# Output projection and feed-forward with their output columns dealt to halves and quarters of the partitions

## The diff under test

Nothing is added or left out in the reference's arithmetic; the sums of a row are made in other groups.

- **mix and gate** are computed apart for own and history tokens. Own tokens (`own_columns`): per unit two matmuls with the same 64 tokens stationary, over the first and the second half of the unit's columns, into partitions 0 to 63 and 64 to 127. History tokens (`early_columns`): 32 tokens stationary (the 2 that are needed and 30 more), four matmuls of 256 columns into the four quarters of the partitions. A token's row is now 512 columns on two halves, and 256 columns on four quarters: 768 in all (`ROW_COLS`).
- **val and down** use `own_columns` too, one unit at a time, so there are no partial sums: `fold`, `d_rows` and the adding matmuls go. Turning rows (`turned`) takes 128x128 transposes, half as many.
- **Order on PE**: the own columns of the attention's four units of mix come ahead of `yv` (before it was one whole unit); in gate own and history tokens alternate in groups of 4 units.
- **norm_rows** works on 128x768 (first) and 128x512 (second). Its statistics lie on several partitions, so each is completed by a small matmul (`row_sums`, jobs `st1` and `st2`): means and squares go to PE as 6 columns, come back by DVE, then POOL's power.
- ACT copies the turned gate to `gbuf` in two instructions; the convolution reads that.
- **Places**: 39 in the rings (`LATE_RAW` counts them; the change's name says 40), 35 units are issued ahead of `g` where 22 were. `SIZE` grows from 50000 to 53840, for which the buffer of POOL's own DMA queue shrinks and the load of `wiq` moves from POOL's to ACT's queue. Gains and the residual rows (`hx`) come in 22 small DMAs, issued early.
- POOL makes the constants of the small matmuls in 17 instructions, one after another, ahead of its first token shift.

```diff
+QUART = D // 4
+OWN_COLS = D // 2
+ROW_COLS = OWN_COLS + QUART
...
-    jobs += ["ym", "mix", "yv", "g", "h1T", "gate0", "val0", "gT0"]
+    jobs += ["ym", "mix", "yv", "g", "st1", "h1T", "h1H", "gate0", "val0", "gT0"]
...
-    return jobs + [f"vT{NB - 1}", "down", "fold"]
+    return jobs + [f"vT{NB - 1}", "down", "st2"]
...
             product(sp, f"z_{NJ - 1}")
             sp.dma_start(wgate, w_gate_up[0]).then_inc(s("w_gate"), 16)
+            sp.wait_ge(s("normed_vector"), len(VECTOR_TILES))
+            for b in range(2):
+                cols, rows = slice(OWN_COLS * b, OWN_COLS * (b + 1)), slice(OWN * b, OWN * (b + 1))
+                sp.dma_start(hx[rows, 0:OWN_COLS], h_own[HIST:WIN, cols]).then_inc(s("residual"), 16)
+                for k, v in enumerate((ln1_g, ln1_b, ln2_g, ln2_b)):
+                    sp.dma_start(gains[rows, k, :], v[:, cols].to_broadcast([OWN, OWN_COLS])).then_inc(s("gains"), 16)
...
+            load_units(RAW + RAW_PARTS + RAW_INV, RAW_LOW)
...
             load_units(EARLY_RAW, RAW_KEYS)
+            product(sp, "hy_2")
+            load_units(EARLY_RAW + RAW_KEYS, RAW_PAIR)
+            product(sp, "hy_3")
+            load_units(EARLY_RAW + RAW_KEYS + RAW_PAIR, RAW_PAIR)
+            product(sp, f"u_{OUT_PAIR}")
+            load_units(EARLY_RAW + RAW_KEYS + 2 * RAW_PAIR, RAW_BLOCKS)
+            product(sp, f"hy_{OUT_PAIR}")
+            load_units(EARLY_RAW + RAW_KEYS + 2 * RAW_PAIR + RAW_BLOCKS, RAW_TOK)
...
+            for v, x in ((half_mean, 0.0), (quarter_mean, 0.0), (flat(signs), 1.0), (flat(sums), LN_EPS)):
+                mean(pool.memset(v, x))
...
                 act.wait_ge(s("decayed"), NJ)
+                act.dma_start(wiq, w_iq[0].rearrange("(k p) n -> p k n", p=P)).then_inc(s("w_index"), 16)
                 A(relu[0:IDX, 1, :], aKi[0:IDX], ACT.Square).then_inc(s("key_squares"), 1)
...
+            def gate_tiles(b):
+                job, nf = f"gT{b}", UP_BLOCKS[b][1] // P
+                product(act, job)
+                v = slot(job)[:, 0:P * nf // 2].rearrange("p (i b t) -> p i b t", b=2, t=OWN)
+                A(gbuf[:, 0:nf, HIST:WIN].rearrange("p (b i) t -> p i b t", b=2), v, ACT.Copy)
...
-            evacuate("down", d_rows, slot("down")[:, :])
...
+                empties(V.scalar_tensor_tensor(hx[:, 0:cols], hx[:, 0:cols], ALPHA, slot(job)[:, 0:cols], ALU.mult, ALU.add), job)
                 evacuated(dve, job)
...
+                V.tensor_tensor(sums[:, 0:q, 3:6], signs[:, 0:q, :], sums[:, 0:q, 0:1].to_broadcast([P, q, 3]), ALU.mult).then_inc(s("row_sums"), 1)
+                product(dve, st)
+                v = banks(st, 6)[:, 0:q]
+                empties(V.tensor_copy(means[:, 0:q, :], v), st)
+                evacuated(dve, st)
+                then(V.tensor_tensor(means[:, 0:q, 3:6], means[:, 0:q, 3:6], means[:, 0:q, 3:6], ALU.mult))
+                V.tensor_reduce(row_var[:, 0:q], means[:, 0:q, 1:6], AX.X, ALU.add).then_inc(s("row_var"), 1)
...
+            def own_columns(job, k, a, n):
+                u, m = FIRST[job] + k, n // 2
+                arrived_unit(u)
+                for b in range(2):
+                    last = pe.matmul(slot(job)[OWN * b:OWN * (b + 1), 0:m], a, raw_weights(u)[:, m * b:m * (b + 1)],
+                                     start=u == FIRST[job], stop=u == LASTU[job])
+                return last
+
+            def early_columns(job, k, a, n):
+                u = FIRST[job] + k
+                for g in range(n // QUART):
+                    last = pe.matmul(slot(job)[BLK * g:BLK * (g + 1), 512:512 + QUART], a, raw_weights(u)[:, QUART * g:QUART * (g + 1)],
+                                     start=u == FIRST[job], stop=u == LASTU[job])
+                used(last, job, k)
...
-            mix(0)
+            for k in range(NJ):
+                mix_own(k)
             begin("yv")
...
-            for k in range(1, KT_D):
-                mix(k)
+            for k in range(NJ):
+                early_columns("mix", k, mix_in(k)[:, 0:BLK], D)
+            for k in range(NJ, KT_D):
+                mix_own(k)
+            for k in range(NJ, KT_D):
+                early_columns("mix", k, mix_in(k)[:, 0:BLK], D)
+
+            row_sums(0)
```

More of the change, by code:

```diff
@@ L258 @@
 N_PAR_DMA = 16
+N_MEAN = 17
 def head_rows(h):
@@ L1457, in _ @@
-            dve.wait_ge(s("gains"), 64)
-            norm_rows(TILES, "mix", 0, "mixed")
-            def tiles_of(job, n):
-                return slot(job)[:, :].rearrange("p (f t) -> p f t", t=P)[:, 0:n // P]
+                if q == 2:
+                    V.bn_stats(stats[:, 1, :], early)
+                then(V.bn_stats(stats[:, 0, :], own))
+                if q == 2:
+                    V.bn_aggr(sums[:, 1, 0:2], stats[:, 1, :])
+                then(V.bn_aggr(sums[:, 0, 0:2], stats[:, 0, :]))
@@ new lines, in norm_rows @@
+                center = V.scalar_tensor_tensor(own, own, means[:, 0, 0:1], gains[:, gain, :], ALU.subtract, ALU.mult)
+                if q == 2:
+                    center = V.scalar_tensor_tensor(early, early, means[:, 1, 0:1], gains_q[:, 0, :], ALU.subtract, ALU.mult)
+                then(center)
+                dve.wait_ge(s("row_rstd"), n + 1)
+                if q == 2:
+                    V.scalar_tensor_tensor(own, own, row_rstd[:, 0:1], gains[:, gain + 1, :], ALU.mult, ALU.add).then_inc(s("mixed"), 1)
+                    V.scalar_tensor_tensor(early, early, row_rstd[:, 1:2], gains_q[:, 1, :], ALU.mult, ALU.add).then_inc(s("mixed"), 1)
+                else:
+                    for half in (slice(0, QUART), slice(QUART, OWN_COLS)):
+                        V.scalar_tensor_tensor(own[:, half], own[:, half], row_rstd[:, 0:1], gains[:, gain + 1, half],
+                                               ALU.mult, ALU.add).then_inc(s("out_ready"), 1)
@@ L1495, in _ @@
             gated(NB - 1)
-            norm_rows(TILES + 1, "fold", 1, "out_ready")
+            norm_rows(1, "down", 2)
         @block.tensor
@@ L1593, in rows_by, with row_sums @@
                     last.then_inc(s("units_used"), 1)
-            def by_halves_of_rows(job, terms, n):
-                for first in range(0, len(terms), 2):
-                    pair = terms[first:first + 2]
-                    for u, ready, _ in pair:
-                        arrived, count = raw_arrival(u)
-                        pe.wait_ge(arrived, 16 * count)
-                        if ready:
-                            evacuated(pe, ready)
-                    blocks = range(0, n, 512)
-                    for c0 in blocks:
-                        cols = slice(c0, min(n, c0 + 512))
-                        for half, (u, _, a) in enumerate(pair):
-                            last = pe.matmul(slot(job)[OWN * half:OWN * (half + 1), cols], a, raw_weights(u)[:, cols],
-                                             start=first == 0, stop=first == len(terms) - 2)
-                            if c0 == blocks[-1] and u != LASTU[job]:
-                                last.then_inc(s("units_used"), 1)
+            def row_sums(n):
+                job = f"st{n + 1}"
+                begin(job)
+                pe.wait_ge(s("means_made"), N_MEAN)
+                pe.wait_ge(s("row_sums"), n + 1)
+                last = mm(slot(job)[:, 0:6], [(half_mean, sums[:, 0, :])])
+                if not n:
+                    last = mm(slot(job)[:, 512:518], [(quarter_mean, sums[:, 1, :])])
                 end_job(last, job)
```

231 lines of the change are left out of this document (145 added, 86 removed).

## The computation

```python
mix = jnp.concatenate([ya, yb], axis=-1) @ w_out[l]
h = layer_norm(ALPHA * h + mix, ln1_g[l], ln1_b[l])
up = h @ w_ffn_up                                   # 1024 x 5632
gate, val = up[..., :D_FF], up[..., D_FF:]
gate = causal_depthwise_conv(gate, conv_w) + conv_b  # width 3
ffn = (jax.nn.gelu(gate) * val) @ w_ffn_down         # 2816 x 1024
h = layer_norm(ALPHA * h + ffn, ln2_g[l], ln2_b[l])
return h[:, N_META:]
```

## The kernel as it stood

| | us |
|---|---|
| median of the 2 runs | 409.99 (408.44 to 411.53) |
| time of the profiled execution | 411.94 |
| its span, first to last instruction of the slowest core (7) | 410.1 |
| spans of cores 0 to 7 | 400.6, 404.7, 387.1, 406.3, 405.7, 386.1, 404.5, 410.1 |
| PE busy | 336.9 (82%) |
| DVE busy | 210.4 (51%) |
| ACT busy | 126.5 (31%) |
| POOL busy | 79.3 (19%) |

### Profiler output for the unedited kernel

How to read it: one execution, slowest core, us unless ns; L and a number is a source line. 1 busy time by engine, 2 the same in 40 slices (tenths; PEclk the granted TensorE clock), 3 DMA queues, 4 the chain that set the end, 5 groups by cost and what they waited for, 6 DMA issues and landing times.

```text
span 410.1 us, 7020 instructions; the slowest of 8 cores (386.1 to 410.1 us)
## 1 busy us (share of the span) xinstructions
PE 336.9 (82%) x2880; PEld 232.1 (57%) x2880; DVE 210.4 (51%) x361; ACT 126.5 (31%) x224; POOL 79.3 (19%) x134
## 2 busy tenths in 40 slices
PE   0139999989499999990597998999967999999981
PEld 0139999763199967750475787899412333445320
DVE  1889221599754497889989556231432021032105
ACT  1564444990223425540214462312200030111000
POOL 4678112014201388820000000000001000000001
PEclk9999999998969996996555899555895999999997
DMA  7952922005912202924500007500699999999000
GB/s 155 274 135 52 251 76 62 0 0 149 250 41 34 71 15 75 345 97 95 188 2 2 3 2 232 233 2 2 205 290 324 330 337 327 321 343 368 24 0 26
DMA packets 40147, 58.82 MB, mean 143 GB/s; under 512 B 13198, under 2 KB 26659, under 8 KB 40117
## 3 DMA queue, kind: packets, MB, share of 16 engines
q1 hardware_dynamic: 39605, 56.68, 44.4%
q10 hardware_dynamic: 368, 1.18, 1.3%
q0 software_dynamic: 144, 0.52, 0.3%
HBM read 56.92 MB, written 1.33 MB: 142 GB/s over the span
## 4 chain that ended last, share of the span: by engine, by line
PE 41%; issue 27%; DVE 17%; DMA 5%; ACT 4%; POOL 3%; POOLq 0%; SPq 0%; DVEq 0%
PE slot L1510 33%; PE slot L1589 4%; DMA w_raw<-w_in 3%; DMA xin<-x_rows 3%; DVE SC L1231 3%; DVE m L1228 2%; DVE Xi L1324 2%; PE slot L1709 2%; DVE ptmp L1322 2%; POOL h_tok L710 2%; PE slot L1623 2%; POOL mv L699 2%; DVE TOK L1352 1%; DVE kiT L1198 1%; DVE tKv L1208 1%
## 5 line engine op out<-in xcount | busy, mean ns | idle before, releaser
L699 POOL TENSOR_TENSOR mv<-mv,mhalf 128x1 f32<-128x1 f32 (+2 forms) x7 | 8.7, 1249 | 235.0 <-DVE mv L1110 235.0
L1510 PE MATMUL slot<-hT_hi,w_hi 128*128 128x264 f32 x176 | 52.8, 300 | 0.0
L1510 PE MATMUL slot<-hT_lo,w_hi 128*128 128x264 f32 x176 | 51.8, 295 | 0.0
L1510 PE MATMUL slot<-hT_hi,w_lo 128*128 128x264 f32 x176 | 51.8, 294 | 0.0
L1510 PEld LDWEIGHTS slot<-hT_hi,w_hi 128*128 128x128 f32 x176 | 35.1, 199 | 0.8 <-ACT csig L872 0.4
L1510 PEld LDWEIGHTS slot<-hT_lo,w_hi 128*128 128x128 f32 x176 | 35.1, 200 | 0.0
L1510 PEld LDWEIGHTS slot<-hT_hi,w_lo 128*128 128x128 f32 x176 | 35.1, 199 | 0.0
L1510 PE MATMUL slot<-TOK,N 32*32 32x64 f32 x352 | 21.5, 270 | 14.0 <-issue 10.3
L1543 PE MATMUL slot<-ident,h_tok 128*128 128x128 f32 (+1 forms) x32 | 7.2, 406 | 26.0 <-POOL h_tok L710 26.0
L1510 PEld LDWEIGHTS slot<-TOK,N 32*32 32x32 f32 x352 | 17.7, 141 | 15.3 <-issue 14.8
L487 DVE TENSOR_TENSOR w_lo<-w_raw,w_hi 128x1024 fp32r<-128x1024 f32 x9 | 12.8, 1418 | 19.9 <-ACT w_hi L834 19.8
(11 more groups left out here) (309 smaller groups left out, 770.6 us busy)
## 6 DMA issues: line engine op xcount, KB each, us to landing
w_raw<-w_in SPq DMA_DIRECT2D x11, 512.0 KB, 7.2
raw_keys<-w_ffn_up SPq DMA_DIRECT2D x9, 512.0 KB, 9.4
raw_keys<-w_ffn_up SPq DMA_DIRECT2D x9, 384.0 KB, 12.9
raw_pairs<-w_ffn_up SPq DMA_DIRECT2D x6, 512.0 KB, 10.7
raw_pairs<-w_ffn_down SPq DMA_DIRECT2D x6, 512.0 KB, 14.8
raw_parts<-w_ffn_down SPq DMA_DIRECT2D x6, 512.0 KB, 16.8
raw_parts<-w_ffn_up SPq DMA_DIRECT2D x5, 512.0 KB, 19.3
w_raw<-w_in SPq DMA_DIRECT2D x8, 256.0 KB, 2.9
```

The lines of the kernel that those rows point to most:

```text
L699: pool.tensor_tensor(mv[0:r, k, 3:4], mv[0:r, k, 2:3], mhalf[0:r, :], ALU.pow).then_inc(s("rstd"), 1)
L1510: last = pe.matmul(dst, a, b, start=n == 0, stop=n == len(pairs) - 1)
```

## A guess before measuring

PE's passes were taken to set the tail, with transfers running ahead. Gate -7.8, width changes +1.3, turning -4.0, mix +0.8, first norm +1.0 and end -2.9 sum to -11.6 us: from 409.99 to 398.4, range 391.5 to 406.

## On the chip

Faster: a run takes 3.1% less time than it did.

Over alternating executions of both on one chip the changed kernel takes 397.39 us median (395.14 to 410.42, 11 executions), the kernel before 408.75 (406.69 to 411.75, 10). Five of the 11 executions (404.76 to 410.42) were slow ones, with one to four cores at a lower granted clock, and the ratio leaves them out: it is 0.9685 with a 95% interval of 0.9647 to 0.9724, faster. The six others have a median of 396.74. Forecast were 398.4, from 391.5 to 406. The profiled execution of after took 395.28, with a span of 392.9 on core 7.

What follows compares the result with a forecast made beforehand.

Steps and rivals of the forecast that it cites:

- Gate and width changes: Gate blocks: history quarters side by side on four tiles save 7.8 us; nine added changes of tile width cost 1.3.
- Turning: Turning of rows in val and down: half as many tiles, by 128x128 transposes without adding, saves 4.0 us.
- Mix: Mix step up to DVE's row sum: added rounds, shorter passes behind y_in and a clock risk together cost 0.8 us.
- PE's clock rises before yv's load: Mix, ahead of yv: at full clock four more rounds of passes cost 1.7 us, so y_in comes 1.7 later.
- A gap of 2 us can cost the clock: Mix, PE waiting for y_in: the passes behind may run slower, bounds 0 and 2.7 us, taken as 1.5.
- First norm: From the row sum to gate0's first pass: 8.5 us instead of 7.6, so +1.0 us (0 to 2.5).
- End: From down's end to the last store: fold steps go, second norm is shorter, stores are more; -2.9 us (-3.6 to -2.0).
- At no cost: POOL's 17 constants, the wiq load and SP's 22 small DMAs cost nothing; wiq at worst 1 us, constants uncovered 2.
- the first: Gate and mix: quarters run two at a time, so gains are lost; about 409.5 us, no change; chance 0.07.
- Half clock in the up projection: The three gate stages: quartered passes bring the half clock, 27 us more, 426 us; chance 0.04.
- Waits for weights: Tail: PE waits for weight loads, so the end would be 403 us; chance 0.02.
- The clock ahead of the tail: Approach to the tail: extra half clock gives about 406 us (chance 0.06), all cores fast below 388 (0.03).

Runs made afterwards that it cites:

- e1: The changed kernel with every matmul of the gate's history tokens issued twice: 406.24 us in one execution, the kernel before beside it 408.33.
- e4: The changed kernel with own and history columns of the gate alternating after every unit instead of every four, 36 more width changes: 399.53 us in one execution.
- e5: The changed kernel with the history tokens' four matmuls per unit going to two column tiles instead of four: 409.46 us in one execution, before beside it 409.23.
- e6: The kernel before without the adding of down's two partial sums (no d_rows, no fold job): 405.34 us in one execution.
- e2: The changed kernel with 11 of its 13 early units issued only behind g: 400.74 us median of 4 executions.
- e12: The changed kernel itself, unedited, run again as base for combined edits: 396.43 us, ratio to the kernel before 0.9677.
- e9: The changed kernel with one own unit of mix ahead of yv instead of four, and raw_keys' loads issued behind hy_3: 386.68 us, ratio to before 0.9444.
- e10: The changed kernel with one own unit ahead of yv, raw_keys' loads behind hy_3, and idle matmuls in the first norm's gaps: 381.16 us, ratio to before 0.9316.
- e7: The changed kernel with the nine raw_keys loads and what follows them issued only when hy_3 has been written: 395.89 us median of 5 executions.
- e8: The changed kernel with three idle matmuls in each of the first norm's two PE gaps: 408.07 us median of 6 executions, ratio to before 0.9632 from two of them.

## Looking back

### Why the prediction was right, and where its steps were not

The mechanism and the direction came out. The size did nearly: -11.4 between the medians, -11.6 forecast, but so close an agreement is luck. Without the five executions named above the medians differ by 12.0, the ratio gives 12.9, and the tail is 13.0 shorter in the mean; the sum was short by about 1.4. On core 7's profiled executions, by its own steps:

- **Gate and width changes**, -7.8 and +1.3, together -6.5. Measured: gate0 16.4 to 12.4, gate1 13.7 to 10.9, gate2 10.3 to 9.2, in all -8.0. Some 0.95 of it is clock: the half-clock start lasted 3.2 us instead of 5.1. "Gate0 starts at half clock as before" was too cautious. Without it -7.0, for 0.43 to 0.465 a unit where 0.46 plus changes stood. e1, e4 and e5 give each part by itself.
- **Turning**, -4.0: 1.82, 1.82 and 1.45 became 0.59, 0.59 and 0.45, -3.5. The base, 1.90 from the earlier trace rows, was the length of a record and not from start to start.
- **Mix**, +0.8 forecast, +0.7 measured, yet on core 7 two of its three parts failed and cancelled. "PE's clock rises before yv's load", so that the added rounds cost 1.7: it rose at 288.1, 4.7 us behind ym where before it was 2.4, and y_in was 3.2 later. "A gap of 2 us can cost the clock", 1.5: the gap came (2.13 us), and the clock behind it was 1.00 over 5.56 us. Core 5 went as the prediction put it: its own units ahead of yv took 3.68, y_in was 9.8 behind ym, and the clock fell behind the gap, 5.35 for the passes that take 3.65. The sum is the same, the row sum 17.7 behind ym on both. On the six other cores the own units took 4.1 to 5.6, and the passes behind the gap 3.65, so there the clock held. Third, the passes behind y_in: 6.1 to the row sum instead of 8.6, as forecast. Core 5's rows (timeline of PE):

```profile
282.68 3.68 PE L1689 MATMUL slot<-w_raw,att_in 128*64 128x512 f32 x16
...
291.83 5.35 PE L1689 MATMUL slot<-raw_parts,y_in 128*64 128x512 f32 x16 [2.12 <-DVE y_in L1517]
```

- **First norm**, +1.0: +0.3. The terms over-sized are the trip to PE and back, 0.76 from the end of the signed means to the copy where 1.0 stood, and POOL's power, 1.15 instead of the 1.54 of before.
- **End**, -2.9: -3.1, with 3.1 for the fold alone (e6).
- **At no cost**: the 17 constants, wiq (issued at 128.5 and there 4.1 us later, first used at 135.3) and the small DMAs caused no wait that shows. POOL's first token shift came at 45.41 instead of 44.83, its second at 50.08 instead of 50.68. That eleven of the 13 early units earn nothing is shown in the tail (e2). Their cover was never thin: the last weights are there 23 us before the end of down.

The terms give -11.6 and core 7's tail -13.4. Ahead of ym the change cost little or nothing: the tail's 13.0 stand beside 12.0 to 12.9 in the time, and beside 13.0 in e12's executions (409.39 less 396.43). In the two profiled ones the slowest core even reached ym sooner (283.4 against 287.2).

Of the rivals, the first has its price shown (e5) and did not happen. Half clock in the up projection did not come: 1.00 from 312.20 to the end of down. Waits for weights: none. The clock ahead of the tail was the rival with substance: all eight cores of after were at 0.50 to 0.60 from about 250 to ym. But six of before were at 0.50 to 0.61 too, the slowest among them, and only cores 2 and 5 kept 1.00, so the time hardly shows it. e9 and e10 show what it is worth: moving the loads takes some 9 us off the approach. That the same loads cost the six cores of before their clock is only argued, as nothing was run that moves them there.

### What to carry to other kernels

When a few stationary columns need all the weights, give them column tiles of their own: eight passes of 256 columns take 0.43 us on four tiles and twice that on two (e5). It pays if one gathers them so that the tile's width changes seldom. Work that fills a wait belongs behind the instruction that starts the wait, not ahead of it. And where PE does small matmuls without a break, look for the moment at which its clock goes, and at what the DMA queues do then: e10's three edits (15 us) were worth more than the whole change (13).

### What was not expected of the hardware

- **The same gap costs the clock or doesn't, and the work ahead of it tells which.** 2.13 us ahead of y_in's passes: core 7 of after kept 1.00, core 5 lost it, and so did core 7 of e7 (0.72 over the six us behind). The profiles of after, e1, e2, e4, e7, e8 and e12 have 54 such cores (without e8's cores 2 and 3). On the 12 that lost the clock the four own units ahead of yv had taken 3.58 to 3.61 us from start to start, all of it at the full clock; on the 42 that kept it 4.02 to 5.67, in part at the half clock. So the cores whose clock had been up longer lost it; why stays open.
- **The half clock ahead of ym.** On core 7 of after a gap of 1.03 us among matmuls of 64 by 64 was followed by 31 us at 0.50 with PE always busy. Such a standstill is not needed: on cores 1 and 6 of before and core 4 of after the clock fell at 249.8 to 254.0 with no gap of PE over 0.21 us in the 20 us ahead. Nor do full queues suffice, as core 7 of e7 shows.
- **PE stood still without a wait** (1.03 us, "issue") in that chunk pair of core 7, with the DMA at 0.96 of its time, and 1.16 us on core 2 at 0.99. What it waited for the trace doesn't say.
- **Idle matmuls pay**: two groups of three of them, 2.8 us each, in waits that were there anyway, saved 2.1 us (e8).
- **A change of tile width costs 0.14 us** whichever way (e4).
